# Casting three weight matrices by whole rows instead of blocks of 512 columns

## The diff under test

The cast of w_out becomes one transfer of the whole matrix, that of FF1 eight transfers of 128 whole rows each, that of FF2 four of 1024 whole rows each. The semaphores follow: FF1 has one for all eight transfers, so the first load of FF1 waits for all of it; the load of a piece of FF2 waits for the cast of its 1024 rows.

```diff
-        cast_out = [sem("cast_out%d" % i) for i in range(2)]
-        cast_1 = [sem("cast_f1_%d" % i) for i in range(8)]
-        cast_2 = [sem("cast_f2_%d" % i) for i in range(8)]
+        cast_out = sem("cast_out")
+        cast_1 = sem("cast_f1")
+        cast_2 = [sem("cast_f2_%d" % i) for i in range(4)]
...
-        def cast_sem(what):
+        def casted_wait(e, what):
             if what[0] == "in":
-                return cast_in[what[1]]
-            if what[0] == "out":
-                return cast_out[what[1]]
-            return cast_1[what[1]] if what[0] == "f1" else cast_2[what[1] * 4 + what[2]]
+                e.wait_ge(cast_in[what[1]], 16)
+            elif what[0] == "out":
+                e.wait_ge(cast_out, 16)
+            elif what[0] == "f1":
+                e.wait_ge(cast_1, 128)
+            else:
+                e.wait_ge(cast_2[what[2]], 16)
...
-                        e.wait_ge(cast_sem(what), 16)
+                        casted_wait(e, what)
...
-            for i in range(2):
-                slices_in(5 + i)
-                e.dma_start(out=wb_out.ap()[:, i * 512:(i + 1) * 512], in_=w_out_d.ap()[:, i * 512:(i + 1) * 512]).then_inc(cast_out[i], 16)
+            slices_in(5)
+            e.dma_start(out=wb_out.ap()[:, :], in_=w_out_d.ap()[:, :]).then_inc(cast_out, 16)
             for i in range(8):
                 slices_in(min(6 + i, 11))
-                e.dma_start(out=wb_1.ap()[:, i * 512:(i + 1) * 512], in_=w_ff1_d.ap()[:, i * 512:(i + 1) * 512]).then_inc(cast_1[i], 16)
-            for i in range(8):
-                r0, c0 = 1024 * (i % 4), 512 * (i // 4)
-                e.dma_start(out=wb_2.ap()[r0:r0 + 1024, c0:c0 + 512], in_=w_ff2_d.ap()[r0:r0 + 1024, c0:c0 + 512]).then_inc(cast_2[i], 16)
+                e.dma_start(out=wb_1.ap()[i * 128:(i + 1) * 128, :], in_=w_ff1_d.ap()[i * 128:(i + 1) * 128, :]).then_inc(cast_1, 16)
+            for i in range(4):
+                e.dma_start(out=wb_2.ap()[i * 1024:(i + 1) * 1024, :], in_=w_ff2_d.ap()[i * 1024:(i + 1) * 1024, :]).then_inc(cast_2[i], 16)
```

## The program it belongs to

```python
ada = silu(c) @ w_ada + b_ada
shift_a, scale_a, gate_a, shift_m, scale_m, gate_m = split(ada, 6)
h = modulate(rmsnorm(x, g_mix), shift_a, scale_a)
gq, gk, gv, gr, gg, mq, mk, mv = split(h @ w_in)
o_gla = rmsnorm(gla_mixer(gq, gk, gv, log_a(gg)), g_gla_out) * silu(gr)
o_moba = moba_mixer(mq, mk, mv, rel_bias)
x = x + gate_a * (concat([o_gla, o_moba]) @ w_out)
h = modulate(rmsnorm(x, g_mlp), shift_m, scale_m)
x = x + gate_m * (square(relu(h @ w_ff1)) @ w_ff2)
return rmsnorm(x, g_final)
```

## Where the time went without the edit

| | |
|---|---|
| time, median of 3 runs | 4124.22 us (4123.23 to 4127.82) |
| the profiled execution | 4128.56 us; span of its slowest core 4126.7 us |
| busy share of the span | PE 89%, DVE 48%, ACT 47% |
| granted TensorE clock, mean | 0.952 (0.7 to 0.8 in the first tenth) |
| q0, DMAs issued by GpSimd | 28512 packets, 26.04 MB |
| q1, DMAs issued by SyncE | 458052 packets, 533.30 MB |
| casts of FF1 and FF2 | 16 issues of 1024 KB, 56.8 us each to landing (median) |
| casts of w_out | 2 issues of 1024 KB, 15.3 us |
| loads of FF1 and FF2 pieces into SBUF | 256 of 1024 KB, 6.4 us |

### Its profile

The page is one execution under the profiler, slowest core; times in us unless marked ns, Lnnn a source line. Parts: engine busy times, 40 slices in busy tenths (PEclk is TensorE's granted clock), DMA queues, the critical chain, the costliest instruction groups (busy, mean ns, idle before and its releaser), DMA issues.

```text
span 4126.7 us, 64776 instructions; the slowest of 8 cores (4111.1 to 4126.7 us)
## 1 busy us (share of the span) xinstructions
PE 3692.3 (89%) x18765; PEld 1590.8 (39%) x19126; DVE 1991.7 (48%) x4132; ACT 1941.5 (47%) x3910; POOL 29.1 (1%) x48
## 2 busy tenths in 40 slices
PE   5675798998999998998989899998999999998988
PEld 2222343343344444333344444443344444443333
DVE  1322556464365546364365646455364646445342
ACT  1222444646544454646544454645544454645631
POOL 1000000000000000000000000000000000000000
PEclk7777899999999999999999999999999999999989
DMA  9599745452355545352354445253354535344243
GB/s 186 129 178 171 141 143 144 123 152 84 113 156 153 152 134 153 119 158 82 106 155 152 150 137 166 87 172 95 103 164 141 166 123 154 103 143 120 87 133 133
DMA packets 486894, 563.50 MB, mean 137 GB/s; under 512 B 29231, under 2 KB 448383, under 8 KB 486564
## 3 DMA queue, kind: packets, MB, share of 16 engines
q1 hardware_dynamic: 458052, 533.30, 43.1%
q0 software_dynamic: 28512, 26.04, 5.5%
HBM read 548.63 MB, written 61.90 MB: 148 GB/s over the span
## 4 chain that ended last, share of the span: by engine, by line
PE 70%; DVE 10%; DMA 6%; issue 6%; ACT 5%; SPq 1%; DVEq 0%; ACTq 0%
PE ps L792 27%; PE ps L828 19%; PE ps L953 7%; PE ps L932 4%; PE ps L799 4%; DMA s_wslot<-wb_in 2%; DMA s_arena<-w_ada 2%; PE ps L941 2%; DMA s_wslot<-wb_out 2%; PE ps L818 2%; DVE s_rp L1316 2%; PE ps L752 1%; ACT s_Pt L1141 1%; DVE s_x L1322 1%; DVE s_qBz L1363 1%
## 5 line engine op out<-in xcount | busy, mean ns | idle before, releaser
L792 PE MATMUL ps<-s_hT,s_wslot 128*128 128x512 bf16 x5487 | 1293.8, 384 | 78.9 <-DMA s_wslot<-wb_in 35.3
L1141 ACT ACTIVATE s_Pt<-ps,s_nbias 128x512 bf16<-128x512 f32 (+3 forms) x1280 | 728.0, 621 | 470.7 <-PE ps L932 239.6
L828 PE MATMUL ps<-s_wslot,s_arena 128*128 128x512 bf16 x3998 | 922.5, 379 | 5.2
L792 PEld LDWEIGHTS ps<-s_hT,s_wslot 128*128 128x128 bf16 x5632 | 542.6, 99 | 708.8 <-issue 114.5
L828 PEld LDWEIGHTS ps<-s_wslot,s_arena 128*128 128x128 bf16 x4096 | 397.9, 98 | 458.7 <-issue 0.2
L1425 DVE TENSOR_TENSOR s_arena<-s_arena 128x512 bf16<-128x512 bf16 x512 | 217.6, 425 | 734.4 <-ACT s_arena L1155 733.1
L1155 ACT ACTIVATE s_arena<-ps 128x512 bf16<-128x512 f32 x512 | 304.4, 595 | 443.4 <-PE ps L792 441.2
L799 PE MATMUL ps<-s_wslot,s_hT 128*128 128x512 bf16 x1502 | 351.4, 390 | 30.4 <-DMA s_wslot<-wb_in 28.6
L953 PE MATMUL ps<-s_Pt,s_Vint 128*128 128x512 bf16 (+3 forms) x1224 | 335.1, 351 | 22.1 <-issue 9.4
L1403 DVE TENSOR_TENSOR s_Pt<-s_Pt,s_Mown 128x256 bf16<-128x256 bf16 (+1 forms) x512 | 127.9, 256 | 344.6 <-ACT s_Pt L1141 331.3
L818 PE MATMUL ps<-s_wslot,s_attnT 128*128 128x512 bf16 x996 | 239.5, 392 | 60.9 <-DMA s_wslot<-wb_out 48.8
(11 more groups left out here) (161 smaller groups left out, 3066.8 us busy)
## 6 DMA issues: line engine op xcount, KB each, us to landing
s_wslot<-wb SPq DMA_DIRECT2D x256, 1024.0 KB, 6.4
s_wslot<-wb_in SPq DMA_DIRECT2D x96, 1024.0 KB, 6.7
s_R<-x SPq DMA_DIRECT2D x128, 512.0 KB, 9.2
s_wslot<-wb_out SPq DMA_DIRECT2D x32, 1024.0 KB, 10.1
out<-s_x SPq DMA_DIRECT2D x64, 512.0 KB, 11.9
s_arena<-w_ada SPq DMA_DIRECT2D x8, 2048.0 KB, 20.1
wb<-w_ff POOLq DMA_DIRECT2D x16, 1024.0 KB, 56.8
s_x<-w_ada SPq DMA_DIRECT2D x4, 2048.0 KB, 20.0
```

Of the source, the lines that this page charges most:

```text
L792: mm = e.matmul(ps[k][:, :], lhsT=wv(sl)[:, kc, c0:c0 + 128], rhs=hT[w][:, kc, :], start=(kc == 0), stop=(kc == 7))
L828: mm = e.matmul(ps[k][:, :], lhsT=uT[:, fc, tt * 128:(tt + 1) * 128], rhs=wv(sl)[:, fl, :], start=(fc == 0), stop=(fc == 31), skip_group_c ...
L1141: e.activation(out=Pt[:, (2 * st + par) % NPT, lo:TB], in_=ps[k][:, lo:TB], func=AF.Exp, bias=nbias[:, h:h + 1], scale=1.0).then_inc(free[ ...
```

## Measured

Run time went up by 0.65%.

The changed kernel takes 4151.8 and 4153.6 us, the one before 4123.2 to 4127.8 us (four runs): ratio 1.0065, 95% interval 1.0046 to 1.0083, some 27 us slower. Disturbed executions of both kernels, which show far longer times, are left out of every time and ratio here.

A forecast was written before the change was run, and what follows sets the result against it. The prediction took the full DMA engines, shared by casts and TensorE's loads in the prologue, as the bound. Its terms, +14 - 20 - 4 = -10 us, gave 4114 us, range 4088 to 4150.

The forecast's parts named there:

- one packet for one: Prologue, 372 to 405 us: casts' and loads' queues advance equally, 2304 against 2306 packets, so longer cast packets win share.
- where the change acts: Only in the prologue, where casts and loads fill the DMA engines; everything after about 460 us keeps its instructions and shifts.
- the first step: Casts in the prologue: priced by rows, FF1 at 1.1 us a row, w_out or FF2 at 0.28 us.
- strongest way to a slower kernel: Prologue casts: contiguous transfers cut into pieces much longer than a row starve the loads until some twelve blocks are cast; 4148 us.
- all slower outcomes together: Whole kernel: the chance that the change makes it slower, 0.35, beside faster 0.42 and within 0.2% 0.23.
- the second step: Prologue loads beside casts: two get longer, +14 us, a later one shorter, -20 us; fewer packets -4 us; sum -10 us.
- an x load and one load of w_out: Loads at 303 us (x) and 372 us (wb_out): casts win share, adding 8 us and 6 us.
- a later load of w_in: The wb_in load at 415 us: casts end earlier, so it sheds about 20 of its 31 us.
- the gain from fewer packets: Cast work in the prologue, 144 us: stays if bytes set the time, with a guessed 4 us gained.
- The 94 ns that the forecast gave a load packet: Loads from 230 to 460 us: time per packet, added to a cast packet's to price a 1 MB load of 64 packets per engine.

## Review

### Why the prediction was wrong

**The main cause.** The changed kernel is 27 us slower (4152.7 against 4125.3 us, medians) because the casts' packets grew from 1 to 32.8 KB while the casts' queue and the loads' queue still advanced one packet for one. From 372 to 405 us the casts sent 144 packets and the loads 144; the loads moved 0.15 MB in place of 3.47 MB. One 1 MB load of weights, on which the second block begins, came only when the casts had run out, and TensorE stood for 71.5 us; before, all its waits for weights from 290 to 560 us had come to 42.3 us. With the transfers and semaphores of the change and packets of 1 KB the loss was gone (ratio 0.9964 to the kernel before, 0.9942 to 0.9986); with packets of one row, 2 and 8 KB, 21 of the 27 us were there; with packets of 512 B the kernel was 1.6% faster than before (interval 1.1 to 2.1%). So neither the smaller number of transfers nor the new semaphores cost it.

The counts agree in short stretches too: from 377 to 400 us they were 96 against 96, and with FF2 alone by whole rows 97 against 97 from 400 to 425 us and 79 against 79 from 425 to 443 us. Casts walked by pieces of 512 B, 1 KB and 2 KB went in packets of those lengths (2.41 MB in 4745 packets, 1.84 MB in 1811, 2.09 MB in 1034), those of FF1 by rows of 8 KB in packets of 7.7 KB on average (1.88 MB in 245, from 293 to 320 us), and the contiguous transfers in 32.8 KB.

**Right: where the change acts.** The forecast put all effect into the first 460 us, where the DMA engines are full and the loads are on the chain. Behind that nothing more is lost: the first squaring of an FF1 result came 29.3 us later, the end of the span 23.2 us.

**Right: one packet for one.** Read from the trace before, 2304 packets against 2306, and held with packets of 1 KB (1811 against 1814), 2 KB (1034 against 1037) and 32.8 KB (144 against 144). With 512 B the counts differ (4745 against 3990 from 342 to 377 us), because one queue or the other was at times empty: from 342 to 346 us the loads moved no packet, from 358 to 362 us 3 cast packets went against 392 of loads.

**Wrong, the first step: a cast packet is one row.** The forecast priced rows of 2 and 8 KB. A block of 512 columns is not contiguous in memory, so there a row was the longest run; whole rows of a whole matrix are contiguous on both sides, and the trace shows runs of 32.8 KB written (112 packets for 3.67 MB). The forecast had this as its strongest way to a slower kernel, and priced it at 4148 us; 4152 and 4154 were measured. But it did not enter the sum, and all slower outcomes together had a chance of 0.35.

**Wrong, the second step: which loads pay.** The sum was +14 us for an x load and one load of w_out, -20 us for a later load of w_in beside which the casts have ended, -4 us for fewer packets: -10. A kernel with just such packets, one row each, took 21 us more than before (ratio 1.0051, 1.0028 to 1.0074). The gain was there, and larger: for the loads of w_out and the later ones of w_in TensorE waited 9.0 us in place of 38.3. What the sum put at nothing are the four loads of w_in ahead of these, with which the second block begins. They did not stand on the chain that ended last, as TensorE waited only 4.1 us for them; beside packets of 2 and 8 KB it waited 54.7 us. The difference, 50.6 us lost and 29.3 us won, is the 21 us. In the changed kernel it is one wait: 71.5 us for the first of these loads, and none for the later ones.

**About right in size, and without effect on the time: the gain from fewer packets.** The forecast guessed 4 us. From 230 to 460 us the engine time of a written MB was 139 us with packets of 1 KB (62.7% of 16 engines over 16.66 MB) and 133 us with 32 KB (60.5% over 16.78 MB), which for the 18.9 MB of these casts is an estimated 7 us less of all 16 engines. But it was 151 us with 512 B (60.1% over 14.68 MB), and that kernel was the fastest. Over these lengths the engine time went nearly by bytes, so the length of a packet mainly set who got the engines. The 94 ns that the forecast gave a load packet is a mean over packets of different lengths, 1.47 KB on average; from 400 to 425 us, where they were of 1 KB (1.96 MB in 1939 packets), it was 70 ns (33.7% of 16 engines), which turns no sign.

**Left open.** The kernels with 1 KB and 512 B packets in 13 transfers are faster than the share by packets alone would make them: the first by 0.4% than the kernel before, which has the same packets. In both, GpSimd stood idle before the issue of a cast, for up to 46 us and 38 us at a time and with no releaser that the profile shows, and the casts' queue had gaps (from 342 to 377 us 2128 cast packets against 3534 of loads with 1 KB packets; from 354 to 366 us 191 against 1693 with 512 B). How much of the gain with 512 B is the share and how much the gaps is not shown, and TensorE's waits for weights fell only from 42.3 to 14.5 us, less than the gain. That the spacing gives the rest was not tested. It does not bear on the loss: in the kernel before the casts kept pace with the loads from 342 to 443 us (7722 packets against 7589), so its queue had no gap to protect them.

### What to carry to other kernels

Where background transfers share full DMA engines with loads that something waits for, look at the packets of both queues in that stretch: where the counts are equal, the bytes are shared in the ratio of the packet lengths, and joining runs into long ones handed the engines to the background here (3.67 MB of casts against 0.15 MB of loads, in 144 packets each). Cut the transfer that is needed last into the shorter runs: 512 B against 1 KB for the loads went with 1.6% less time and not a byte less, though the casts' engine time per MB rose from 139 to 151 us and part of that gain is unexplained. And price every load that runs beside the background, also those off the chain that ended last: here it was they that paid, and the earlier end of the casts helped only the loads behind them.

### What was not expected of the hardware

A cast between two contiguous regions of DRAM went in packets of 32.8 KB written (4.7 us each: 99.1% of 16 engines for 33 us over 112 packets), for rows of 2 KB and of 8 KB alike (16.78 MB of both in 704 packets, tiny ones among them, from 230 to 460 us). The engine time per written MB stayed within 133 and 151 us from 32 KB to 512 B. And the issues themselves grew long: SyncE spent some 126 us in four issues of loads, where it had spent 31, and the x loads behind them were issued at 434 us in place of 359 us.
